# Expert weights in 8 KB runs per partition, with strided transposes to match, in a hybrid decoder layer

## The edit

Half h of a weight matrix used to hold the rows of chunks k, with row (h k p) on partition p: each partition receives four separate runs of 2 KB (w_e1, w_e3) or two of 4 KB (w_e2). Now partition p holds consecutive rows (p h k), one run of 8 KB per partition and load. To match, token transpose k takes columns k, k + 8, k + 16, ... of `xb`, and inner transpose k takes columns k, k + 4, k + 8, ... of `hh`. Sizes, counts and the order of all instructions are the same.

```diff
@@ load_piece @@
                 w = t[("w_e1", "w_e3", "w_e2")[q // 2]][0].rearrange("g e d f -> (g e) d f")[bass.ds(e, 1)]
-                src = w.rearrange("g (h k p) n -> h p (g k) n", h=2, p=P)[q % 2]
+                src = w.rearrange("g (p h k) n -> h p (g k) n", h=2, p=P)[q % 2]
                 sp.dma_start(eraw[q], src).then_inc(moe_in[q], 16)
@@ x_transposes @@
                     last = te.transpose(psum[:, 4 + k // HALF, (k % HALF) * P:(k % HALF + 1) * P],
-                                        xb[:, k * P:(k + 1) * P], ident[:])
+                                        xb.rearrange("p (d k) -> p k d", k=KD)[:, k, :], ident[:])
@@ hh_transposes @@
-                    last = te.transpose(psum[:, 6, k * P:(k + 1) * P], hh[:, k * P:(k + 1) * P], ident[:])
+                    last = te.transpose(psum[:, 6, k * P:(k + 1) * P],
+                                        hh.rearrange("p (f k) -> p k f", k=KF)[:, k, :], ident[:])
```

## The computation

```
h = rmsnorm(x, ln_ffn)                          # 1024 tokens x 1024
gate = ...                                      # top-1 group, top-2 experts in it
a = einsum('nd,edf->nef', h, w_e1[g])           # w_e1: 1024 x 512 per expert
u = einsum('nd,edf->nef', h, w_e3[g])           # w_e3: 1024 x 512
y = y + einsum('nef,efd->nd', silu(a) * u * gate, w_e2[g])   # w_e2: 512 x 1024
out = rmsnorm(x + y, ln_final)
```

## The kernel as it stood

| | us |
|---|---|
| median of 3 runs | 1503.87 |
| lowest, highest | 1502.44, 1504.01 |
| profiled execution: its time, its span | 1502.68, 1500.7 |
| TensorE busy (span) | 1395.2 (93%) |
| VectorE busy | 745.7 (50%) |
| ScalarE busy | 657.8 (44%) |
| GpSimd busy | 208.9 (14%) |

### Its profile

How to read it: one execution, slowest core, us unless ns; L and a number is a source line. 1 busy time by engine, 2 the same in 40 slices (tenths; PEclk the granted TensorE clock), 3 DMA queues, 4 the chain that set the end, 5 groups by cost and what they waited for, 6 DMA issues and landing times.

```text
span 1500.7 us, 20181 instructions
## 1 busy us (share of the span) xinstructions
PE 1395.2 (93%) x7773; PEld 1166.6 (78%) x7774; DVE 745.7 (50%) x811; ACT 657.8 (44%) x949; POOL 208.9 (14%) x271
## 2 busy tenths in 40 slices
PE   5999999899988888999999998997999999999991
PEld 4789998688954445999988768996888888888870
DVE  6545405712045554325710532367666666886762
ACT  6223314311157665105521531243566565776553
POOL 2000012000034341000000000001132111343220
PEclk9999999999999999999999999998999999999995
DMA  4111100120000005023311010167697777998877
GB/s 149 57 56 48 37 29 1 44 69 28 29 1 1 1 0 197 29 85 113 113 43 42 3 43 29 71 249 259 236 349 225 232 228 224 344 368 298 267 233 252
DMA packets 92955, 190.64 MB, mean 127 GB/s; under 512 B 3980, under 2 KB 38920, under 8 KB 92888
## 3 DMA queue, kind: packets, MB, share of 16 engines
q1 hardware_dynamic: 85336, 163.10, 30.4%
q0 software_dynamic: 7552, 26.60, 7.1%
HBM read 163.99 MB, written 25.69 MB: 126 GB/s over the span
## 4 chain that ended last, share of the span: by engine, by line
PE 78%; DVE 6%; DMA 5%; issue 5%; ACT 4%; POOL 1%; SPq 0%; DVEq 0%; POOLq 0%; ACTq 0%
PE psum L1604 15%; PE psum L1605 14%; PE psum L1606 14%; PE psum L1946 5%; PE psum L1948 5%; PE psum L1947 5%; DMA expert_raw_b<-in_w_e 3%; PE psum L1962 2%; PE psum L1960 2%; PE psum L1961 2%; PE psum L1856 2%; PE psum L1786 2%; PE psum L1834 1%; PE psum L1787 1%; PE psum L1591 1%
## 5 line engine op out<-in xcount | busy, mean ns | idle before, releaser
L1604 PE MATMUL psum<-w_split,act_split 128*128 128x256 f32 x896 | 256.3, 286 | 9.4 <-DVE act_split L1312 5.0
L1605 PE MATMUL psum<-w_split,act_split 128*128 128x256 f32 x896 | 254.9, 284 | 0.0
L1606 PE MATMUL psum<-w_split,act_split 128*128 128x256 f32 x896 | 254.9, 284 | 0.0
L1604 PEld LDWEIGHTS psum<-w_split,act_split 128*128 128x128 f32 x896 | 173.5, 194 | 10.8 <-DVE act_split L1312 5.9
L1605 PEld LDWEIGHTS psum<-w_split,act_split 128*128 128x128 f32 x896 | 173.6, 194 | 0.3 <-issue 0.2
L1606 PEld LDWEIGHTS psum<-w_split,act_split 128*128 128x128 f32 x896 | 173.4, 194 | 0.0
L1604 PE MATMUL psum<-act_split,w_split 128*128 128x512 f32 x384 | 151.1, 393 | 9.3 <-DVE w_split L1053 9.3
L1946 PE MATMUL psum<-act_split,xT_split 128*128 128x512 f32 x384 | 152.6, 398 | 2.4 <-DVE xT_split L1514 2.2
L1606 PE MATMUL psum<-act_split,w_split 128*128 128x512 f32 x384 | 150.9, 393 | 0.0
L1605 PE MATMUL psum<-act_split,w_split 128*128 128x512 f32 x384 | 150.8, 393 | 0.0
L1948 PE MATMUL psum<-act_split,xT_split 128*128 128x512 f32 x384 | 150.4, 392 | 0.0
(11 more groups left out here) (326 smaller groups left out, 2527.1 us busy)
## 6 DMA issues: line engine op xcount, KB each, us to landing
expert_raw_b<-in_w_e SPq DMA_DIRECT2D x64, 1024.0 KB, 8.4
expert_raw_a<-in_w_e SPq DMA_DIRECT2D x32, 1024.0 KB, 6.4
arena<-in_w_in SPq DMA_DIRECT2D x14, 1024.0 KB, 5.1
arena<-in_x SPq DMA_DIRECT2D x16, 512.0 KB, 6.6
arena<-in_w_out SPq DMA_DIRECT2D x4, 1024.0 KB, 5.1
arena<-in_w_mk SPq DMA_DIRECT2D x4, 1024.0 KB, 5.2
arena<-in_w_mv SPq DMA_DIRECT2D x4, 1024.0 KB, 5.1
arena<-in_w_mq SPq DMA_DIRECT2D x4, 1024.0 KB, 5.1
```

The source lines that it names most:

```text
L1604: te.matmul(o, lhs(0, k), rhs(0, k), start=(k == 0), stop=False)
L1605: te.matmul(o, lhs(0, k), rhs(1, k), start=False, stop=False)
L1606: last = te.matmul(o, lhs(1, k), rhs(0, k), start=False, stop=(k == n - 1))
```

## On the chip

The edit hardly moved the run time (-0.14%).

Over 19 executions the changed kernel takes 1502.33 us (1500.57 to 1503.98), over 19 the kernel before 1503.87 us (1502.44 to 1507.35). The ratio is 0.9986, 95% interval 0.998 to 0.9993: faster by 0.14%, about 2.1 us (the two medians alone are 1.5 us apart). The profiled executions do not show it as a difference of spans: both are 1500.7 us.

A forecast was written before the change was run, and what follows sets the result against it. The prediction took TensorE to bound the expert stage where the change acts. It put 0 us for the loads and transposes and 1 us for the gather on 1504 us: 1505 us, range 1500 to 1536.

The forecast's parts named there:

- The first half: Expert stage: TensorE sets the end, busy for 149.65 of 150 and all of 120 us from 1050 to 1320 us.
- The second half: Expert stage: where the DMA engines are fullest, TensorE is still busy for 26.00 of 26 us; no weight load holds it.
- faster weight loads: Expert weights: larger runs may shorten the loads, but no TensorE wait was found that they would end.
- first token gather: TensorE's one wait for a transfer, 1.5 us; it shares the DMA engines with expert 1's loads: about 1 us either way.
- likeliest case: Token and inner transposes: the operand read with a step goes at the same pace, 0 us.
- rival: Transposes: strided operand loaded at half the pace, 0.22 instead of 0.11 us each, 31 us, 1535 us; nearly as likely as no change.

## Review

### Why the prediction was wrong

**What bounds the stage.** The prediction said that TensorE sets the end of the expert stage and that the DMA engines, though full, hold it nowhere. The first half was right for most of the stage: of the stretch from 1050 to 1320 us TensorE is busy for 269.65 of 270 us before and 269.43 after. The second half is the step that failed: the prediction put the worth of faster weight loads at nothing, because TensorE's own list of waits named no weight load. It read that late pieces held ScalarE for 5.8 us in all. That is the second matrix w_e2 alone; with 3.5 us for w_e1 and 1.7 us for w_e3 it is 11.0 us, and 0.6 us in the changed kernel. The delay is handed on: late w_e2 piece, then ScalarE's high parts of the next expert, VectorE's low parts, then the low part of the tokens, for which TensorE waited 0.52 us under the name of VectorE. A w_e1 piece that came 2.89 us late did the same two blocks earlier. The periods from block to block, 18.20 and 18.55 instead of 17.73 us, lay in 1346 to 1401 us, just behind the fully busy stretch that the prediction had looked at. From 1346 to 1401 us TensorE was busy for 54.26 of 55 us before and 55.00 after.

**Where it could have been read.** The profile of the kernel before had the answer in its chain of work that ended last: "DMA expert_raw_b<-in_w_e 3%" of the span, three weight loads of 12.13, 14.47 and 15.05 us between 1321 and 1379 us. The prediction's rows of that chain begin at 1401.33 us, right behind them.

**The main cause.** The time fell because 8 KB runs let the DMA engines bring the weights faster where they are full: 405 instead of 370 GB/s from 1320 to 1346 us, the same 163.10 MB of the queue in 56664 instead of 85336 packets. (The two other kernels with new loads have 401 and 400 GB/s there, the one with the old loads and the new transposes 379.) The w_e2 piece at 1373 us was 3.4 us late before and on time after. With the new loads alone, transposes untouched, the kernel took 1501.14 us against 1504.15 (ratio 0.9976, interval 0.9965 to 0.9988). With the new loads only inside the loop over the experts, where the first token gather keeps its old length, it took 1502.19 us (0.9987, 0.9978 to 0.9997), and with half the bytes in the old layout 1502.56 (0.9988, 0.9977 to 0.9999). With the new transposes alone it took 1504.43 us (1.0005, 0.9996 to 1.0015), and one block period was 20.39 instead of 17.75 us behind a piece that was 4.1 us late. Of 63 executions with whole pieces in the old layout 18 took over 1505 us, of 52 with new or halved loads none.

**The first token gather.** The prediction gave it 1 us either way and then put that microsecond on the slow side. The sign was wrong: it takes 7.48 and 7.39 us in the two kernels whose first loads, too, are in 8 KB runs, and 8.22, 8.21, 8.06 and 8.27 us in the four others. That is 0.6 to 0.9 us of gain. It is read from one trace of each kernel; the times of the runs are too wide to show it.

**The strided transposes.** The likeliest case, the same pace, was right. The rival, an operand loaded at half the pace for 31 us, did not come. The load of one operand did get longer in the trace, 140 to 188 ns at a step of 32 bytes and 139 to 210 ns at 16 bytes, but loads and matmuls run side by side: in the changed kernel eight loads take 1382.54 to 1383.62 us and their matmuls 1382.77 to 1383.81. Eight token transposes take 0.88 instead of 0.87 us and four inner ones 0.47 instead of 0.44. A block takes 0.02 us more, and 24 blocks about 0.5 us. The Trainium skill (SBUF — State Buffer, "Specifications (TRN2)", on cachelines) says that each access that crosses to a new 16-byte line pays a penalty; the traces agree for the load itself (+34% and +51%), while the pace of the transposes fell by 1% and 7% only. Another passage of that page ("Door 1: The DMA port swizzle") says that fp32 may be strided by 4 elements for free; the load with the step of 4 elements took 210 instead of 139 ns here, and the measurement decides.

**The sum.** The prediction had 0 for the loads and transposes and +1 for the gather: 1505 us. In the traces it is -1.3 for the long periods (-2.6 against the trace of the kernel with the transposes alone), -0.7 for the gather and +0.5 for the transposes: -1.5 to -2.8 us, and the ratio of 0.9986 says -2.1. The measured time lies in the range of 1500 to 1536 us and within 0.2% of before, but the change does make the kernel faster, where the forecast was a shade slower; and the upper 30 us of the range were spent on the rival that did not come. That the time came out within 0.2% of before was right for the transposes; for the loads it was luck, as nothing in the prediction bounded the term that it left out.

### What to carry to other kernels

Where DMA is full and an engine between the load and TensorE waits for it, follow that wait to the end: in an in-order queue it comes back as a wait of TensorE for something quite different. Compare the length of successive blocks rather than the busy share; two blocks that were 0.5 and 0.8 us too long hid in a stretch that was over 98% busy. Look, too, for an engine whose own turn is a little longer than TensorE's (17.90 against 17.73 us for VectorE here): it uses up the reserve that would have covered a late load. Read the chain that ended last in full: a stretch of it that runs through loads says that they matter there, even beside a TensorE that is busy for 98.7% of the time. Here longer runs per partition raised the rate of a full DMA stretch without moving a byte less, and a strided operand in the transposes was nearly free: the loads of the operand took a third to a half longer, a block 0.02 us.

### What the hardware showed that was not expected

- An operand of a transpose with a step of 16 bytes loaded more slowly (210 ns) than one with 32 bytes (188 ns), both against 140 ns without a step. The two read different buffers (`hh` and `xb`) in groups of four and eight, so the step need not be the reason for the difference between the 210 and the 188; this was not tried apart.
- Packets of 8 KB instead of 2 and 4 KB raised the rate in the fullest stretch from 370 to 405 GB/s, though the DMA engines were already shown as fully busy.
- The granted clock in the first 37.5 us is 1.00 in some executions and 0.77 in others. The last product of the router starts at 1000.31 and 1000.43 us in the traces of the first kind, and at 1001.11 to 1002.15 us in those of the second: about 1 us or more, as much as the effects looked for here. In all six traces the first kind goes with a mean clock of 0.977 or 0.978 and the second with 0.971 or 0.972; the medians of the executions of these two kinds are 1.3 us apart, before and after alike.
